# State-space scan with x as the stationary operand in column halves, and steps that take both directions of four heads in turn

### Which function is being tuned?

```python
def ssd_chunk_scan(xs, dt, a, bm, cm, h0):
    def step(h, inp):
        xc, dtc, ac, bc, cc = inp
        cum = jnp.cumsum(ac, axis=1)
        seg = cum[:, :, None, :] - cum[:, None, :, :]
        decay = jnp.exp(jnp.where(causal, seg, -jnp.inf))
        cb = jnp.repeat(jnp.einsum('btgn,bsgn->btsg', cc, bc), SSD_HPG, axis=-1)
        y_intra = jnp.einsum('btsh,bsh,bshp->bthp', cb * decay, dtc, xc)
        ...
        return h_new, y_intra + y_inter

# both directions, added up
y_f, h_f = ssd_chunk_scan(xs, dt_f, a_f, bm, cm, h0_f)
y_b, h_b = ssd_chunk_scan(flip(xs), flip(dt_b), flip(a_b), flip(bm), flip(cm), h0_b)
y = y_f + flip(y_b) + lp['ssd_d'].astype(F32)[:, None] * xs.astype(F32)
```

### What was edited?

`within` swaps its operands: x*dt (64 columns a head) is the weight and the decay matrix (128 columns) moves. The result is by features, and an even head fills partitions 0 to 63, an odd one 64 to 127, of one PSUM block. The steps are ordered quad by quad with both directions in turn, so that a PSUM bank (8 heads) is complete after 4 steps. ScalarE then copies the bank to SBUF (`half_out`), TensorE transposes it back to the same bank in four transposes (`turn_half`), and VectorE adds it to `ys` (`evacuate`, one bank at a time). `within` of a tile's first two steps waits for one product of GpSimd each, in place of all three.

```diff
--- before.py
+++ after.py
@@ -229,9 +229,9 @@
 FIRST_LAYER.update({sem: len(names.split()) for sem, names in STEPS.items()})
 FIRST_LAYER.update({n: 2 * first for n, first in NORMS.items()})
 for _names, _n in (
-        ("cb_full cbm_ready y_evac b_full b_done kdt_full "
+        ("cb_full cbm_ready b_full b_done kdt_full "
          "kdt_ready kv_full kv_done eb_ready qkd_ready sc_full gy_full gy_done qk_full qk_turned att_prep o_raw o_done", TT),
-        ("p_ready yz_ready yt_act yt_dve rows_full row_ready", 2 * TT),
+        ("p_ready y_evac yh_ready yh_full yz_ready yt_act yt_dve rows_full row_ready", 2 * TT),
         ("bc_full diff_done dm_ready e_ready m_ready ymm_done s_full nmax_ready p_exp pt_full pt_ready o_full", 8 * TT)):
     FIRST_LAYER.update(dict.fromkeys(_names.split(), _n))
 
@@ -338,6 +338,7 @@
             o[0] += n
             return v if len(shape) == 1 else view(v, *shape)
 
+        y_turn = [att[:, 2 * n:2 * n + 2, 512:768] for n in range(2)]
         dt_raw = sm(TT, 32)
         dt = sm(TT, 32)
         da = sm(TT, 32)
@@ -909,7 +910,7 @@
                 if kq >= 3:
 
                     pe.wait_ge(s("diff_done", l), count("diff_done", l, kq - 2))
-                d, quad = k // 4, k % 4
+                quad, d = k // 2, k % 2
                 for i in range(4):
                     h = d * 16 + quad * 4 + i
                     ins = pe.matmul(ps[:, SPREAD[kq % 3], i * P:(i + 1) * P],
@@ -918,18 +919,26 @@
 
             def within(q, t, k):
                 kq = q * 8 + k
-                d, quad = k // 4, k % 4
+                quad, d = k // 2, k % 2
                 pe.wait_ge(s("m_ready", l), count("m_ready", l, kq + 1))
-                if k == 0:
-                    pe.wait_ge(s("pool_x", l), count("pool_x", l, 3 * q + 3))
-                    if q:
-                        pe.wait_ge(s("y_evac", l), count("y_evac", l, q))
+                if k < 2:
+                    pe.wait_ge(s("pool_x", l), count("pool_x", l, 3 * q + k + 1))
+                if q and k % 4 == 0:
+
+                    pe.wait_ge(s("y_evac", l), count("y_evac", l, 2 * q - 1 + k // 4))
                 for i in range(4):
-                    h = quad * 4 + i
-                    ins = pe.matmul(ps[:, 5 + h // 8, (h % 8) * SP:(h % 8 + 1) * SP],
-                                    mm[kq % 2][:, i * P:(i + 1) * P], xw[q % 2][d][:, h * SP:(h + 1) * SP],
-                                    start=(d == 0 and h % 8 == 0), stop=(d == 1), skip_group_check=True)
+                    h, odd = quad * 4 + i, i % 2
+                    ins = pe.matmul(ps[64 * odd:64 * odd + 64, 5 + h // 8, (h % 8) // 2 * P:((h % 8) // 2 + 1) * P],
+                                    xw[q % 2][d][:, h * SP:(h + 1) * SP], mm[kq % 2][:, i * P:(i + 1) * P],
+                                    start=(d == 0 and h % 8 < 2), stop=(d == 1), skip_group_check=True)
                 ins.then_inc(s("ymm_done", l), 1)
+
+            def turn_half(n):
+
+                pe.wait_ge(s("yh_ready", l), count("yh_ready", l, n + 1))
+                for i in range(4):
+                    ins = pe.transpose(ps[:, 5 + n % 2, i * P:(i + 1) * P], y_turn[n % 2][:, i // 2, i % 2 * P:(i % 2 + 1) * P], ident)
+                ins.then_inc(s("yh_full", l), 1)
             pe.wait_ge(s("cum_ready", l), count("cum_ready", l, 1))
             steps = []
             for q, t in enumerate(tiles):
@@ -946,10 +955,13 @@
                     steps.append((q, t, k))
                     if len(steps) > 2:
                         within(*steps[-3])
+                    if len(steps) % 4 == 0 and len(steps) > 4:
+                        turn_half(len(steps) // 4 - 2)
             within(*steps[-2])
             within(*steps[-1])
-
-            pe.wait_ge(s("y_evac", l), count("y_evac", l, len(tiles)))
+            turn_half(2 * len(tiles) - 1)
+
+            pe.wait_ge(s("y_evac", l), count("y_evac", l, 2 * len(tiles)))
             pe.wait_ge(s("cbm_ready", l), count("cbm_ready", l, len(tiles)))
             n_inter = 0
             for k in range(4):
@@ -1460,12 +1472,21 @@
                     ins = act.activation(gT[0:16, d, half * CTX:(half + 1) * CTX],
                                          ps[lo:lo + 16, bank_of(l, "gates", 0), 0:CTX], ACT.Copy)
             ins.then_inc(free["act"], 1)
+            def half_out(n):
+
+                act.wait_ge(s("ymm_done", l), count("ymm_done", l, 4 * n + 4))
+                if n >= 2:
+                    act.wait_ge(s("yh_full", l), count("yh_full", l, n - 1))
+                act.activation(y_turn[n % 2], view(ps[:, 5 + n % 2, :], 2, 256), ACT.Copy).then_inc(s("yh_ready", l), 1)
             for kq in range(8 * n_t):
                 act.wait_ge(s("dm_ready", l), count("dm_ready", l, kq + 1))
                 act.activation(dd[kq % 3], dd[kq % 3], ACT.Exp).then_inc(s("e_ready", l), 1)
+                if kq % 4 == 2 and kq > 4:
+                    half_out(kq // 4 - 1)
                 for kind, t in fills(l, kq):
                     place = {"v": gv, "attq": att[:, :, 0:512]}[kind]
                     act_group(act, l, kind, t, place[:, t, :])
+            half_out(2 * n_t - 1)
             for t in range(TT):
                 act_group(act, l, "attkv", t, att[:, t, 512:768])
 
@@ -1694,7 +1715,7 @@
 
             def diff(q, t, k):
                 kq = q * 8 + k
-                h = (k // 4) * 16 + (k % 4) * 4
+                h = (k % 2) * 16 + (k // 2) * 4
                 d3 = view(dd[kq % 3], 4, P)
                 if kq >= 3:
 
@@ -1711,14 +1732,13 @@
                 if kq >= 2:
                     dve.wait_ge(s("ymm_done", l), count("ymm_done", l, kq - 1))
                 dve.tensor_tensor(view(mm[kq % 2], 4, P), view(dd[kq % 3], 4, P),
-                                  bc_mid(cbm[:, k // 4, (k % 4) // 2, :], 4), ALU.mult).then_inc(s("m_ready", l), 1)
-            def evacuate(q, t):
-                dve.wait_ge(s("ymm_done", l), count("ymm_done", l, 8 * (q + 1)))
+                                  bc_mid(cbm[:, k % 2, k // 4, :], 4), ALU.mult).then_inc(s("m_ready", l), 1)
+            def evacuate(n):
+                q, half = n // 2, n % 2
+                dve.wait_ge(s("yh_full", l), count("yh_full", l, n + 1))
                 dve.wait_ge(s("pool_x", l), count("pool_x", l, 3 * (q + 1)))
-                for g in range(2):
-                    part = ys[:, t, g * 512:(g + 1) * 512]
-                    ins = dve.tensor_tensor(part, ps[:, 5 + g, :], part, ALU.add)
-                ins.then_inc(s("y_evac", l), 1)
+                part = ys[:, tiles[q], half * 512:(half + 1) * 512]
+                dve.tensor_tensor(part, ps[:, 5 + half, :], part, ALU.add).then_inc(s("y_evac", l), 1)
 
             dve.wait_ge(s("mod_saved", l), count("mod_saved", l, 64))
             if l == 0:
@@ -1736,11 +1756,12 @@
                     diff(q, t, k)
                     if k:
                         decay(q, t, k - 1)
-                    elif q:
-                        evacuate(q - 1, tiles[q - 1])
+                    if q and k == 4:
+                        evacuate(2 * q - 1)
                 decay(q, t, 7)
-            evacuate(len(tiles) - 1, tiles[-1])
-            dve.wait_ge(s("y_evac", l), count("y_evac", l, len(tiles)))
+                evacuate(2 * q)
+            evacuate(2 * len(tiles) - 1)
+            dve.wait_ge(s("y_evac", l), count("y_evac", l, 2 * len(tiles)))
             n_inter = 0
             for k in range(4):
                 for d in range(2):
```

### Where does the old version spend its time?

The page is one execution under the profiler, slowest core; times in us unless marked ns, Lnnn a source line. Parts: engine busy times, 40 slices in busy tenths (PEclk is TensorE's granted clock), DMA queues, the critical chain, the costliest instruction groups (busy, mean ns, idle before and its releaser), DMA issues.

```text
span 2870.7 us, 59416 instructions
## 1 busy us (share of the span) xinstructions
PE 2634.7 (92%) x27148; PEld 1612.4 (56%) x27148; DVE 695.3 (24%) x1434; ACT 454.4 (16%) x782; POOL 197.5 (7%) x187
## 2 busy tenths in 40 slices
PE   5998889999999989999999839988999889999995
PEld 3456654555554556666666515655778546666663
DVE  3425465211132320000000045355313300000001
ACT  2211122142200200000000022214230100000000
POOL 2001010012000020000000010110020000000000
PEclk7988999999999979999999969999999799999998
DMA  9440011111175299999999741221214589999994
GB/s 346 149 164 30 31 58 59 39 50 44 45 291 193 107 311 397 403 399 393 404 404 404 279 154 61 74 88 59 89 45 162 208 324 405 405 398 398 400 402 146
DMA packets 142996, 632.85 MB, mean 220 GB/s; under 512 B 13664, under 2 KB 28800, under 8 KB 108064
## 3 DMA queue, kind: packets, MB, share of 16 engines
q1 hardware_dynamic: 114832, 575.17, 51.7%
q0 software_dynamic: 12816, 42.62, 4.2%
q10 hardware_dynamic: 15232, 13.38, 1.4%
HBM read 604.26 MB, written 26.86 MB: 220 GB/s over the span
## 4 chain that ended last, share of the span: by engine, by line
PE 82%; DVE 6%; issue 5%; DMA 4%; ACT 1%; POOL 1%; SPq 0%; ACTq 0%; POOLq 0%; DVEq 0%
PE ps L868 33%; PE ps L1215 22%; PE ps L1240 11%; PE ps L1091 2%; PE ps L929 1%; PE ps L915 1%; PE ps L1199 1%; PE ps L1115 1%; DVE hT L1638 1%; PE ps L1228 1%; PE ps L1058 1%; DMA ring<-in_w_mod 1%; PE ps L828 1%; DMA ring<-in_w_br_c 1%; DMA tok_idx<-tok_scratch 1%
## 5 line engine op out<-in xcount | busy, mean ns | idle before, releaser
L1215 PE MATMUL ps<-arena,hT 128*32 128x256 f32 x13056 | 718.5, 382 | 3.0 <-DVE hT L2107 3.0
L1215 PEld LDWEIGHTS ps<-arena,hT 128*32 128x32 f32 x13056 | 419.8, 111 | 290.1 <-issue 8.2
L868 PE MATMUL ps<-hT,ring 128*128 128x512 f32 (+1 forms) x1280 | 475.6, 525 | 10.1 <-DVE hT L1638 6.7
L868 PEld LDWEIGHTS ps<-hT,ring 128*128 128x128 f32 x1280 | 242.3, 192 | 204.3 <-issue 184.2
L868 PE MATMUL ps<-ring,hT 128*128 128x512 f32 (+2 forms) x768 | 284.5, 529 | 1.7 <-DVE arena L1985 1.7
L2114 DVE TENSOR_TENSOR hT<-ps,arena 128x768 f32<-128x768 f32 x34 | 32.5, 957 | 1045.5 <-ACT arena L1588 1045.5
L868 PEld LDWEIGHTS ps<-ring,hT 128*128 128x128 f32 x768 | 145.4, 210 | 124.7 <-issue 121.1
L1240 PE MATMUL ps<-arena,hT 128*32 128x256 f32 x3264 | 186.4, 384 | 10.4 <-ACT hT L1592 8.8
L1240 PE MATMUL ps<-xb,hT 128*32 128x256 f32 x3264 | 182.6, 379 | 0.0
L868 PE MATMUL ps<-arena,ring 128*128 128x512 f32 (+1 forms) x512 | 166.9, 487 | 3.2 <-ACT arena L1560 1.7
L1240 PEld LDWEIGHTS ps<-arena,hT 128*32 128x32 f32 x3264 | 103.7, 111 | 80.1 <-issue 14.2
(11 more groups left out here) (293 smaller groups left out, 2204.4 us busy)
## 6 DMA issues: line engine op xcount, KB each, us to landing
arena<-in_w SPq DMA_DIRECT2D x170, 2048.0 KB, 9.7
xb<-in_w SPq DMA_DIRECT2D x34, 2048.0 KB, 10.5
ring<-in_w_in SPq DMA_DIRECT2D x30, 2048.0 KB, 7.9
ring<-in_w_mod SPq DMA_DIRECT2D x24, 2048.0 KB, 11.7
y_scratch<-arena ACTq DMA_DIRECT2D x136, 96.0 KB, 7.5
ring<-in_w_br_c SPq DMA_DIRECT2D x4, 2048.0 KB, 12.3
ring<-in_w_out SPq DMA_DIRECT2D x4, 2048.0 KB, 12.5
ring<-in_w_br_a SPq DMA_DIRECT2D x4, 1024.0 KB, 5.0
```

The costliest lines, as they stand in the source:

```text
L868: ins = pe.matmul(dst, left(k), right(k), start=(k == 0), stop=(k == ks - 1))
L1215: ins = pe.matmul(ps[32 * q:32 * q + 32, 2 + g, m * 256:(m + 1) * 256], xT[:, k, g * 32:(g + 1) * 32], ex_slot[slot][:, kk, q * 256:(q + 1 ...
```

### How fast was the old version?

| | before |
|---|---|
| median of 3 runs | 2868.5 us (2868.24 to 2875.98) |
| the profiled execution | 2872.55 us, span 2870.7 us |
| mean granted TensorE clock | 0.947 |
| TensorE matmul busy (PE) | 2634.7 us, 92% |
| VectorE busy (DVE) | 695.3 us, 24% |
| ScalarE busy (ACT) | 454.4 us, 16% |
| GpSimd busy (POOL) | 197.5 us, 7% |
| chain that ended last, by engine | PE 82%; DVE 6%; issue 5%; DMA 4% |
| scan loop of layer 0 | about 216 to 362 us of the span |
| scan loop of layer 1 | about 1830 to 1900 us of the span |

### Faster or slower?

Change in run time: -0.27%.

| | before | after |
|---|---|---|
| median | 2871.02 us (20 runs) | 2863.09 us (20 runs) |
| ratio to before, 95% interval | | 0.9973 (0.9965 to 0.9982) |
| the profiled execution | 2872.55 us, span 2870.7 us | 2860.83 us, span 2859.0 us |
| mean granted TensorE clock | 0.947 | 0.950 |
| PE / DVE / ACT busy | 2634.7 / 695.3 / 454.4 us | 2628.3 / 695.1 / 460.8 us |

By the ratio the change saves 7.7 us (5 to 10 us). The forecast was 14 us.

A forecast was written before the change was run, and what follows sets the result against it. TensorE and VectorE were taken to run the scan loops at nearly the same pace, about 1.8 us a step. 5 us behind wide groups plus 9 us at tile ends made 14 us: 2868.5 to 2854.5, predicted 2855 us, range 2844 to 2866.

The forecast's parts named there:

- all on TensorE's path, which the later stages follow: Whole kernel: the 14 us won in the scan loops lie on TensorE's path and reach the end, giving 2854.5 us.
- The ends of tiles: Scan loops: half banks added earlier without the wait; three ends in layer 0, one in layer 1, 2 to 2.5 us each.
- GpSimd's products go on slowing VectorE: Scan loops: what GpSimd's products cost VectorE was forecast to stay; no size given.
- The stretches behind the wide groups: Scan loops: VectorE waits less for TensorE right behind wide projection groups, about 0.5 us in each of 10 stretches, 5 us.
- VectorE's pace: Scan steps: VectorE's three operations of 0.69, 0.43 and 0.68 us keep a step at 1.8 us, limiting the gain.
- The product in column halves: Scan steps: two heads' passes overlap, eight taking 0.44 us instead of 0.89, 21 us less TensorE work over 48 steps.
- The turns: Scan loops: 12 turns of four transposes at 0.2 us each add up to 9 us of TensorE work.
- The other side: Halves don't overlap, turns add 9 us and wait for ScalarE's copy, half the tile-end gain left: near 2876 us; slower 0.08.

### Why the prediction had the right direction and nearly twice the measured size

The prediction was 14 us faster, 2855 us, from three terms: 5 us in the stretches behind the wide projection groups, 9 us at the ends of tiles, and all of it passed on to the end, because the change lies on TensorE's path. The kernel took 2863.09 us, 7.7 us less than before.

**The main cause of the gain in the scan loops** is that a PSUM bank is complete after four steps and is added to `ys` while the next four run, so that VectorE no longer holds TensorE at a tile's end. With the new order and the early addition alone, old operands, no copy and no turn, the two loops were 10.8 us shorter. With the whole change they are 12.2 us shorter (205.7 to 193.5 us). Of the gain in the kernel's time the order and the early addition make about half: 7.5 us, where the whole change gives 15.5 us with its code moved to where TensorE doesn't stall in the last expert; 3.7 us, where it gives 7.7 us, with the code placed so that both stall there for over 4 us. The other half came with the product in halves, though the loops hold only 1.4 us of it. No run shows where all of it arises.

**The main cause of the missing part** is that the gain wasn't passed on in full: the instructions that the change adds to TensorE's program moved the code behind them, and in the last expert, just behind the loop over the experts, TensorE stood still for 4.60 us after 4 matmuls, where it had stood for 1.64 us after 57. From there to the end the kernel takes 3.8 us longer. In each of the six kernels with such a stall TensorE went on 1.3 to 1.6 us after a 16 KB packet of instructions had landed. Moving the code of the changed kernel by 150 more instructions that do nothing took the stall away, and it was then 15.5 us faster than before (11.5 to 20 us). Moving the code of the order-only kernel by 102 brought a stall of 4.43 us into it, and of its 7.5 us 3.7 were left.

The forecast step that failed is "all on TensorE's path, which the later stages follow": of 12.2 us won in the loops 7.7 us reached the end, and the longer tail takes 3.8 of the 4.5 us between them. The sum of its two terms, 14 us, was 1.8 us above the 12.2 us of the loops.

Point by point:

- **The ends of tiles, 9 us.** The size was about right and the places were not. The three ends in layer 0 gave 3.2, 2.9 and 2.1 us, 8.1 in all. Some 1.4 us of them are not the wait itself: the wide groups behind the first two waits took 7.92 and 7.56 us in place of 8.49 and 8.36 us, the first at a granted clock of 0.89 and not 0.82. The one in layer 1 gave nothing, for there the wide groups stand closer together and TensorE had no such wait at a tile's end before. That GpSimd's products go on slowing VectorE was right: its operations of 0.43 and 0.69 us take 2.03 and 2.38 us beside them, and 3.55 us of the wait remain at each of the first two ends.
- **The stretches behind the wide groups, 5 us.** In layer 0 they gave 2.5 us, of which 1.4 is the first wide group taking 7.36 and not 8.77 us, at a granted clock of 0.95 and not 0.80; layer 1 gave 1.6 us. That group took 8.57 to 8.77 us in the three kernels with the product on full columns and 7.22 to 7.52 us in the four with halves, so it belongs to the change, and the forecast had no term for it. The reason that was given, VectorE's pace, is the right one, but that pace is about 1.7 us a step (1.66 us in the middle of a tile) and not the 1.8 us that its three durations add up to, as they overlap. Part of the gain is spent: the addition of the second bank now stands in the middle of the next tile. With the additions of the changed kernel put back to the tile's end those stretches of layer 0 were 5.4 us shorter than before, and the tile ends only 1.1 us.
- **The product in column halves, 0.44 us in place of 0.89 us.** The halves do overlap: eight passes load their weights in 0.42 us where it was 0.97 us. What was left out is the change of shape: TensorE's step went from 1.78 to 1.68 us, not to 1.34, since 0.37 us a step go where it turns from full columns to halves and back. With `spread` in halves as well the step was 1.31 us where nothing else held it. This cost the kernel little, as VectorE's 1.66 us would have set the pace in any case.
- **The turns, up to 9 us.** Mis-sized on the safe side: four transposes take 0.4 us, 12 turns 5 us. ScalarE's copy held TensorE once in layer 0, for 0.70 us, behind the last tile.
- **The other side** (halves that don't overlap, 2876 us) did not come.

What stays open: with its code moved the changed kernel gained 7.8 us by the ratios, and its tail accounts for 5.0 of them; the intervals leave room for either. Moved by 256 instructions in all it should have stalled as the kernel before did, for 1.64 us after 57 matmuls, and why it didn't is not known. Also, from the first layer's loop on, single stretches differ by some us from one profile to the next with no pattern by kernel that could be found, beyond the first stage behind layer 0's loop, which took 47.5 us in the kernel after and 50.1 us in the order-only one. From the end of layer 1's loop to the same later projection it was 264.1 us in the kernel after and 269.5 in the order-only one, at granted clocks of 0.97 and 0.94. The profiled execution of the order-only kernel was the slowest of its ten (2870.91 us, median 2862.22 us), so its trace is good for the loops and the tail and not for the sum.

### What carries over to other kernels?

Ask first which hand-over at a stage's end a change shortens. Ordering the steps so that a PSUM bank is complete early, and adding it while the next one fills, gave 10.8 of the 12.2 us in the loops and about half of the gain in time, with none of the new products, copies and transposes. Before passing TensorE into column halves, count how often it has to change back; here each round cost 0.37 us, and putting the neighbouring product into halves too took that away. When a change adds instructions ahead of a loop exit, look at the code behind that exit in the trace: a stall of kind "issue" that moves by as many instructions as were added is the place of the code, and it can be shifted with idle instructions at a point where the engine waits anyway. Compare two versions of a kernel only after looking for this: here moving the code alone changed the time by 7.8 us in one pair of kernels and by 3.8 us in the other.

### What did the runs show of the hardware?

- **Code is loaded in pieces of 256 instructions, and behind a loop's exit TensorE can catch up with the loading.** The stall began 57, 55, 6 or 4 matmuls into the product for code that was moved by 0, 4, 102 or 106 instructions, two instructions to a matmul, and stayed at 4 for 768 = 3 x 256 more. In that last kernel the queue that loads instructions moved three packets more than in the kernel after, which are these two rows of the profiles' pages, of the kernel after and of the one with `spread` in halves:

```profile
q8 instruction: 89, 1.46, 0.2%
```

```profile
q8 instruction: 92, 1.51, 0.2%
```

  The times of these packets fit the stall. In the kernel after none starts from 2337.72 to 2810.13 us, while the loop over the experts repeats. Then one lands at 2811.08 us and the next at 2817.11 us, and TensorE, which stood still after its fourth matmul, goes on at 2818.48 us. In the seven traces the second packet lands 5.8 to 6.8 us behind the first, and in the six with a stall TensorE goes on 1.3 to 1.6 us behind that landing. So the piece comes at nearly the same time in all of them, and the stall is long where TensorE needs it early.

  1.46 MB over 89 packets are 16.4 KB each. The Trainium skill, "Runtime: NRT & Kernel Launch", section "Instruction fetch mechanics", says that an engine's instructions come in blocks of 16 KiB, 256 instructions, and that a branch out of the fetched window forces a wait for the target's page. The trace agrees with the block's size. The same section calls the cost of crossing a block mostly hidden. Here it was up to 4.6 us where the crossing came 4 matmuls into the product, 0 to 1.6 us where it came after 55 or more.
- **The stall cost about its own length, and the slow matmuls around it are not its doing.** In the kernel after the 90 matmuls behind it took 7.60 us, while 96 of the same size take about 5.4 us in every expert of the loop. But in the kernel with its code moved, which has no stall, the 96 took 8.06 us. Both follow a wait of 3.8 us for ScalarE, and the granted clock, between its two levels of 1.2 and 2.4 GHz (0.5 and 1), is the same in both (windows of the moved kernel, then of the kernel after; the clock is the third number from the end):

```profile
2811.00:2819.00 8.00, 8.00 (x100) 4.05 (x104) 0.00 (x0) 0.00 (x0) 0.00 (x0) 0.66 0.49 184
```

```profile
2818.50:2826.00 7.50, 7.50 (x96) 4.54 (x99) 0.00 (x0) 0.00 (x0) 0.00 (x0) 0.67 0.01 2
```

  The tails of the two differ by 5.0 us, for a stall of 4.60 us.
- **With the product in halves the clock rose sooner behind a wait.** TensorE runs at 0.50 right behind the wait of 5.3 us at the start of layer 0's loop in both kernels. Over the wide group that follows the granted clock was 0.80 before and 0.95 after.
- **Column halves of 64 ran at twice the rate of full columns for the same number of passes.** With both products of a step in halves, the next product begins 0.43 us behind eight passes of `within`, where eight passes on full columns take 0.89 us.
